# Other estimates in the planner that lays the order of a 2-layer hybrid decoder step

## The chip, the cores and the metric

The kernel runs on 8 cores of one Trainium2 chip. Every core runs the same program: one prompt sequence of 2048 tokens and 16 sample sequences of 8 tokens (together 128 tokens), with the same weights. No data goes from core to core. The metric is the device time in microseconds of the slowest core.

## The reference, cut to what matters

Each of the two layers is `h = h + W_out(sum of three gated branches of RMSNorm(h))`, then `h = h + W2 relu(W1 RMSNorm(h))^2`.

```
proj = rms_norm(h) @ w_in          # 1024 x 7696: q, k, v, gates, pool input, u, v
branch_a = (rms_norm(GLA(q, k, v, g_log, state)) * silu(g_out)) @ w_br_a
branch_b = pool_mix(xp, history) @ w_br_b          # windows 2, 4, 8, 16
branch_c = (gelu(u) * (tril(W_s) gelu(v) + b)) @ w_br_c
h = h + (ga * branch_a + gb * branch_b + gc * branch_c) @ w_out
h = h + (relu(rms_norm(h) @ w_ff1) ** 2) @ w_ff2
```

GLA is gated linear attention with 4 heads, a carried state of 128 x 256 per head, and a decay per token and channel. The prompt starts from a zero state; every sample sequence starts from a state of its own, which is loaded and whose successor is stored. The outputs are the normed activations, the new states, the pooling histories and the spatial-gate rows of the samples.

## The kernel before, in words

**Tiling.** The 2176 tokens of a core are 17 tiles of 128: tile 0 holds the samples, 1 to 16 the prompt. The tiles are grouped in five blocks of 3, 3, 3, 4 and 4 tiles, so that the moving side of a matmul is 384 or 512 wide. Weights pass through a ring of seven slots (`wring`): GpSimd (POOL) issues one transfer for a chunk of 1024 x 512 (2 MB in HBM, turned to bf16 on the way). All other transfers are issued by SyncE (SP): the token tiles `xt` (three buffers), the sample states `Sf` (five buffers) and their stores, the spilled branch results, the results.

**Stages of a layer.** (1) Norm of the tiles (Square, Ln, Exp on ScalarE, the scaling on VectorE, eight transposes on TensorE, a copy to `hn`). (2) The GLA stage: `gla_project`, `gla_gate` and `gla_scan` of each block, and `gla_sample`, which takes 32 steps (a load of `Sf`, a cast on POOL to `Sinb`, two groups of matmuls, two updates on VectorE, a store). The projections of the next block are what fills TensorE between the steps of the scan. (3) `mix_block`: pooling and spatial gating. (4) `gate_block`, (5) `out_block`, (6) `ff1` and `ff2`.

**What sets the order.** The program is not written in the order in which it runs. Each operation is recorded as a node with its engine, the time `occ` in which it holds the engine, a latency `lat` after it, and what it depends on. `lay_out` then places all nodes by list scheduling: in each round it takes, over the five engines, the ready node with the earliest planned start (ties go to the earlier recorded one; on ScalarE a node that needs another activation table is held to start 400 ns later than it could). It also gives each PSUM tile its bank. `schedule` emits the nodes in the order found, with `ORDERS = 1`, so exactly one order is made. On the chip each engine then runs its own instructions strictly in that order, and waits on semaphores where an operand isn't there. The planner's times therefore decide only who stands ahead of whom on each engine, and in which bank; the instructions themselves are the same.

The lines that the change touches are all in `lay_out`. `dma_at` holds, for each of the two issuing queues (index 3 is SP, 4 is POOL), the planned time at which its last transfer has moved. A transfer's time is its bytes over the rate of its queue, stretched while the other queue is planned to be busy, and 2500 ns later it counts as landed. The readiness of a successor is the planned end of a node (with its `lat`: 190 ns on TensorE, 125 on ScalarE, 90 on VectorE, 0 for a transfer) plus 60 ns; only from TensorE to TensorE nothing is added. The 60 ns are also added between two operations of one engine.

`setup`, `rstd_of`, `norm_to_hn` and `vgrp` in `gla_project` are what the first 50 us consist of. Weight chunk 0 (`v0`) is loaded in two halves, `first[0]` and `first[1]`.

Of the kernel before, what the change touches and what calls it, by code (L numbers as in the profile page):

```python
# [146 lines left out]
def build_program():  # L147
# [44 lines left out]
    PE = Eng(nc, nc.tensor, "pe")  # L192
# [54 lines left out]
    def lay_out(seed):  # L247

        rng = np.random.default_rng(seed)
        key_of = [n.rank + a for n, a in zip(nodes, (rng.random(len(nodes)) * 4.0 * (seed > 0)).tolist())]  # L250
        swap = 400.0 if seed == 0 else float(rng.integers(0, 1300))
        engines = (PE, ACT, DVE, SP, POOL)
        num = {id(E): i for i, E in enumerate(engines)}
        free = [0.0] * 5
        ready = [[] for _ in engines]
        bank_at = [0.0] * 8
        bank_of = [None] * 8
        opened = set()
        need = [n.need for n in nodes]
        rdy = [0.0] * len(nodes)  # L260
        kof = {id(b): None for b in tiles_in_order}
        left = {id(b): b.left for b in tiles_in_order}
        last = {id(b): 0.0 for b in tiles_in_order}
        oldest = 0
        aset = None
        dma_at = [0.0] * 5
        order = []
        for n in nodes:
            if need[n.idx] == 0:
                ready[num[id(n.E)]].append(n)  # L270
        for _ in range(len(nodes)):
            while oldest < len(tiles_in_order) and id(tiles_in_order[oldest]) in opened:
                oldest += 1
            best = None
            for e in range(5):
                f = free[e]
                pick = None
                for n in ready[e]:
                    s = rdy[n.idx]
                    if s < f:  # L280
                        s = f
                    if pick is not None and s > pick[0][0] and s > f + 30.0:
                        continue
                    bk = None
                    for b in n.tiles:
                        if kof[id(b)] is None:
                            can = [k for k in b.allowed if bank_of[k] is None]
                            if not can or (len(can) < 2 and b is not tiles_in_order[oldest]):
                                bk = -1
                                break  # L290
                            bk = min(can, key=lambda k: bank_at[k])
                            if bank_at[bk] > s:
                                s = bank_at[bk]
                            break
                    if bk == -1:
                        continue
                    c0 = max(s, f + 30.0)
                    key = key_of[n.idx]
                    if e == 1 and n.aset is not None and n.aset != aset:
                        key += 60  # L300
                        c0 += swap
                    c = (c0, key)
                    if pick is None or c < pick[0]:
                        pick = (c, s, n, bk)
                if pick is not None and (best is None or pick[1] < best[1]):
                    best = pick
            assert best is not None, "no node can be placed"
            _, s, n, bk = best
            e = num[id(n.E)]
            occ = n.occ  # L310
            if e == 1 and n.aset is not None and n.aset != aset:
                occ += 1300.0
                aset = n.aset
            ready[e].remove(n)
            free[e] = s + occ
            fin = s + occ + n.lat
            if n.byts:
                at0 = max(dma_at[e], s + occ)
                other = dma_at[7 - e]
                work = n.byts / (310.0 if e == 3 else 233.0)  # L320
                both = max(0.0, other - at0)
                dma_at[e] = at0 + (both + work - both / 2 if work > both / 2 else work * 2)
                fin = dma_at[e] + 2500.0
            for b in n.tiles:
                i = id(b)
                if kof[i] is None:
                    kof[i] = bk
                    bank_of[bk] = b
                    opened.add(i)
                left[i] -= 1  # L330
                if fin > last[i]:
                    last[i] = fin
                if left[i] == 0:
                    bank_of[kof[i]] = None
                    bank_at[kof[i]] = last[i]
            order.append(n)
            for m in n.succ:
                j = m.idx
                t = fin + 60.0 if e != 0 or m.E is not PE else fin - n.lat
                if t > rdy[j]:  # L340
                    rdy[j] = t
                need[j] -= 1
                if need[j] == 0:
                    ready[num[id(m.E)]].append(m)
        return max(free), order, kof
# [3 lines left out]
    def schedule():  # L349
        seen = set()  # L350
        for n in nodes:
            for b in n.tiles:
                if id(b) not in seen:
                    seen.add(id(b))
                    tiles_in_order.append(b)
        _, order, kof = min((lay_out(seed) for seed in range(ORDERS)), key=lambda r: r[0])
        for b in tiles_in_order:
            b.k = kof[id(b)]
        for n in order:
            n.fn(real(n.reads), real(n.writes), real(n.late))  # L360
# [928 lines left out]
```

How the kernel before makes its waits and increments, by code:

```python
    def wait(self, tok):  # L43
        if tok is None:
            return
        sem, val = tok
        if sem is self.sem and self.name == "pe":
            return
        k = id(sem)
        if self.seen.get(k, 0) >= val:
            return
        self.e.wait_ge(sem, val)
        self.seen[k] = val
# [1 line left out]
    def tok(self, inst):  # L55
        self.cnt += 1
        inst.then_inc(self.sem, 1)
        return (self.sem, self.cnt)
# [311 lines left out]
            def fn(rs, ws, lt):  # L370
                k = self.i % len(self.sems)
                self.i += 1
                sem = self.sems[k]
                if self.cnt[k] > 0:
                    self.E.wait((sem, 16 * self.cnt[k]))
                acquire(self.E, rs, ws)
                for b in after:
                    self.E.wait(b.w)
                self.E.e.dma_start(out=out, in_=in_).then_inc(sem, 16)
                self.cnt[k] += 1
                release((sem, 16 * self.cnt[k]), rs, ws)
# [287 lines left out]
        def fn(rs, ws, lt):  # L669
            acquire(POOL, rs, ws)
            for view, src in todo:
                nc.gpsimd.dma_start(out=view, in_=src).then_inc(slot_sem[k], 16)
                slot_cnt[k] += 1
            release((slot_sem[k], 16 * slot_cnt[k]), rs, ws)
```

## Time and profile before

| what | value |
|---|---|
| median of 3 runs | 2421.77 us (2421.16 to 2514.57) |
| profiled execution | 2417.76 us |
| its span on the slowest core (core 0) | 2416.7 us |
| spans of the 8 cores | 2408.0 to 2416.7 us |
| TensorE busy | 2357.0 us (98%) |
| VectorE, ScalarE, GpSimd busy | 1281.8, 858.8, 124.9 us |
| mean rate of the transfers | 91 GB/s |

A busy TensorE is not one at its peak: the ends of matmuls are modelled. The stages can be told apart in time: the first layer's start and GLA stage run to about 310 us, the other stages of the layer to about 1254 us; the second layer's GLA stage runs to about 1500 us, the rest to the end. "Idle before" in a row is the time that the engine stood still just before the instructions of the row, and behind the arrow stands what ended it.

### The profile page before, as it was taken

To read this page: it belongs to the slowest core of one execution; us is meant where nothing else is said; L and a number is where in the kernel's file an instruction comes from. 1 tells how busy PE (TensorE), PEld (TensorE's weight loads), DVE (VectorE), ACT (ScalarE), POOL (GpSimd) and SP (SyncE) were. 2 spreads that over 40 slices of the span, in tenths; PEclk is the share of its full clock that TensorE was granted. 3 is DMA by queue.
4 is the path that set the end of the run, shared out by engine and by line. 5 is a ranking of instruction groups with operands and counts; after the bars stand their busy time and mean duration, and the time that the engine had idled before them with its cause. 6 is when DMAs were issued, how large, how long until landed. Compare 5 with 4: busy or idle time off the path is not lost.

```text
span 2416.7 us, 40952 instructions; the slowest of 8 cores (2408.0 to 2416.7 us)
## 1 busy us (share of the span) xinstructions
PE 2357.0 (98%) x13666; PEld 1249.5 (52%) x13666; DVE 1281.8 (53%) x2271; ACT 858.8 (36%) x1786; POOL 124.9 (5%) x167
## 2 busy tenths in 40 slices
PE   5999999999999999999999999999999999999998
PEld 3565555546445454545555545455554554545453
DVE  3786774344466443434656866644434744434355
ACT  3876743222233121212356657322222321111133
POOL 2021100000000000000000110000000000000000
PEclk9999999999999999999999999999999999999999
DMA  9553946255283050505272559341824422222112
GB/s 171 139 176 104 181 132 131 72 91 113 70 157 53 1 70 1 70 1 104 85 138 62 154 122 183 107 101 63 138 83 94 107 44 35 36 35 36 18 62 88
DMA packets 177652, 219.19 MB, mean 91 GB/s; under 512 B 13706, under 2 KB 161674, under 8 KB 174344
## 3 DMA queue, kind: packets, MB, share of 16 engines
q0 software_dynamic: 83152, 78.46, 23.8%
q1 hardware_dynamic: 94296, 138.12, 17.9%
q8 instruction: 115, 1.88, 0.3%
q14 instruction: 89, 0.73, 0.1%
HBM read 240.41 MB, written 55.05 MB: 122 GB/s over the span
## 4 chain that ended last, share of the span: by engine, by line
PE 89%; ACT 3%; DMA 3%; DVE 2%; issue 2%; POOL 0%; DVEq 0%; ACTq 0%; SPq 0%; POOLq 0%
PE ps L452 88%; PE ps L465 1%; DMA wring<-w_in 1%; ACT L415 1%; DMA xt<-xp 1%; DMA gla_s<-Sf 1%; DVE Sf L426 0%; ACT rsg L415 0%; DVE hx L426 0%; ACT go L415 0%; DMA Sf<-sgla 0%; DVE U L426 0%; DVE tmp L426 0%; DMA pool_s<-xptok 0%; DVE xn L426 0%
## 5 line engine op out<-in xcount | busy, mean ns | idle before, releaser
L452 PE MATMUL ps<-hn,wring 128*128 128x384 bf16 (+1 forms) x6400 | 1248.5, 348 | 2.6 <-ACT rsg L415 1.1
L452 PEld LDWEIGHTS ps<-hn,wring 128*128 128x128 bf16 x6400 | 623.4, 98 | 538.6 <-issue 7.9
L452 PE MATMUL ps<-wring,a 128*128 128x512 bf16 x2176 | 477.5, 379 | 0.2 <-DVE a L423 0.2
L415 ACT ACTIVATE rl<-ps 128x384 f32<-128x384 f32 (+1 forms) x320 | 170.6, 533 | 644.3 <-PE ps L452 538.2
L423 DVE TENSOR_TENSOR h<-h,ps 128x512 f32<-128x512 f32 x340 | 233.1, 687 | 257.1 <-PE ps L452 256.4
L452 PEld LDWEIGHTS ps<-wring,a 128*128 128x128 bf16 x2176 | 212.6, 98 | 253.1 <-issue 0.7
L423 DVE TENSOR_TENSOR a<-rl 128x384 bf16<-128x384 f32 (+1 forms) x320 | 195.6, 612 | 277.8 <-ACT rl L415 272.8
L415 ACT ACTIVATE sg<-ps 128x384 f32<-128x384 f32 (+1 forms) x240 | 128.1, 534 | 445.3 <-PE ps L452 313.4
L452 PE MATMUL ps<-wring,hn 128*128 128x512 bf16 (+1 forms) x952 | 192.7, 353 | 12.3 <-DMA wring<-w_in 10.8
L423 DVE TENSOR_TENSOR tmp<-sg,ps 128x384 f32<-128x384 f32 (+1 forms) x160 | 97.2, 608 | 155.2 <-ACT sg L415 81.5
L452 PE MATMUL ps<-OBs,wring 128*128 128x384 bf16 (+1 forms) x640 | 143.9, 347 | 0.0
L423 DVE TENSOR_TENSOR acc<-sg,ps 128x384 f32<-128x384 f32 (+1 forms) x80 | 48.6, 608 | 174.1 <-PE ps L452 169.1
L452 PEld LDWEIGHTS ps<-wring,hn 128*128 128x128 bf16 x952 | 92.0, 99 | 90.1 <-issue 16.5
L452 PE MATMUL ps<-H4s,wring 128*128 128x384 bf16 (+1 forms) x640 | 130.7, 347 | 0.0
L452 PE MATMUL ps<-wring,mg 128*128 128x512 bf16 x544 | 120.3, 379 | 0.0
L426 DVE SCALAR_TENSOR_TENSOR tmp<-ps,vec_t,rsg 128x256 f32<-128x256 f32 x136 | 62.6, 478 | 55.3 <-ACT rsg L415 53.7
L452 PEld LDWEIGHTS ps<-H4s,wring 128*128 128x128 bf16 x640 | 62.6, 98 | 55.4
L452 PEld LDWEIGHTS ps<-OBs,wring 128*128 128x128 bf16 x640 | 62.6, 98 | 55.0
L452 PEld LDWEIGHTS ps<-wring,mg 128*128 128x128 bf16 x544 | 52.6, 98 | 60.4
L672 POOL DMA_DIRECT2D wring<-w_ff x32 | 28.0, 875 | 1060.8 <-PE ps L452 1059.1
L415 ACT ACT_TABLE_LOAD x49 | 62.9, 1283 | 34.3 <-PE ps L452 32.1
L426 DVE SCALAR_TENSOR_TENSOR U<-U,eblP,ps 128x256 f32<-128x256 f32 x128 | 56.3, 475 | 20.2 <-PE ps L452 19.2
(141 smaller groups left out, 1751.3 us busy)
## 6 DMA issues: line engine op xcount, KB each, us to landing
wring<-w_ff POOLq DMA_DIRECT2D x32, 1024.0 KB, 14.8
wring<-w_in POOLq DMA_DIRECT2D x29, 1024.0 KB, 16.3
Sf<-sgla SPq DMA_DIRECT2D x64, 256.0 KB, 3.8
gla_s<-Sf SPq DMA_DIRECT2D x64, 256.0 KB, 3.2
H4s<-H_d SPq DMA_DIRECT2D x12, 768.0 KB, 5.9
OBs<-OB_d SPq DMA_DIRECT2D x12, 768.0 KB, 5.0
h_d<-h SPq DMA_DIRECT2D x17, 512.0 KB, 3.2
h<-h_d SPq DMA_DIRECT2D x17, 512.0 KB, 8.1
```

The lines of the kernel that those rows point to most:

```text
L415: op(ACT, lambda: nc.scalar.activation(out=now(out), in_=now(in_), func=func, **kw), reads, writes, occ, 125.0, SETS.get(func))
L423: op(E, lambda: E.e.tensor_tensor(out=now(out), in0=now(in0), in1=now(in1), op=alu), reads, writes, occ, 90.0)
L426: op(DVE, lambda: nc.vector.scalar_tensor_tensor(out=now(out), in0=now(in0), scalar=scalar, in1=now(in1), op0=op0, op1=op1), reads, writes ...
L452: inst = nc.tensor.matmul(now(m[0]), m[1], m[2], start=m[3], stop=m[4], **kw)
L465: inst = nc.tensor.transpose(now(o), i, ident_ap)
L672: nc.gpsimd.dma_start(out=view, in_=src).then_inc(slot_sem[k], 16)
```

## The change

Three numbers of the planner are replaced. Both queues are planned to be busy until 4000 ns at the outset, instead of free at once. SP's rate goes from 310 to 290 bytes a ns, POOL's from 233 to 245. The addition at a hand-over goes from 60 to 200 ns, between two operations of one engine other than TensorE as well. No instruction is added, removed or altered; what may change is the order on each engine, the banks, and with the order on ScalarE the number of table loads.

```diff
@@ -263,7 +263,7 @@
-        dma_at = [0.0] * 5
+        dma_at = [4000.0] * 5
@@ -317,7 +317,7 @@
                 at0 = max(dma_at[e], s + occ)
                 other = dma_at[7 - e]
-                work = n.byts / (310.0 if e == 3 else 233.0)
+                work = n.byts / (290.0 if e == 3 else 245.0)
                 both = max(0.0, other - at0)
@@ -336,7 +336,7 @@
             for m in n.succ:
                 j = m.idx
-                t = fin + 60.0 if e != 0 or m.E is not PE else fin - n.lat
+                t = fin + 200.0 if e != 0 or m.E is not PE else fin - n.lat
                 if t > rdy[j]:
                     rdy[j] = t
```

## Rows read from the trace of the kernel before

**Rows 1.** The page, part 1: busy time, share and instructions of each engine.
```profile
PE 2357.0 (98%) x13666; PEld 1249.5 (52%) x13666; DVE 1281.8 (53%) x2271; ACT 858.8 (36%) x1786; POOL 124.9 (5%) x167
```

**Rows 2.** Busy time by stage: stretch, length, engines, granted clock, DMA share, GB/s.
```profile
0.00:60.00 60.00, 32.74 (x235) 21.21 (x236) 21.50 (x45) 21.75 (x50) 12.44 (x22) 0.97 1.07 171
60.00:310.00 250.00, 236.19 (x1826) 145.84 (x1825) 191.23 (x418) 189.46 (x404) 31.05 (x41) 0.99 0.65 156
310.00:1254.00 944.00, 943.24 (x5103) 484.09 (x5102) 461.70 (x741) 246.14 (x499) 33.31 (x42) 1.00 0.39 79
1254.00:1500.00 246.00, 235.96 (x1704) 136.53 (x1702) 170.30 (x389) 168.39 (x358) 26.43 (x37) 0.99 0.54 124
1500.00:2417.00 917.00, 908.89 (x4806) 461.82 (x4804) 437.09 (x680) 233.09 (x475) 21.63 (x25) 1.00 0.32 71
```

**Rows 3.** TensorE's waits: for whom, us in total, times, longest.
```profile
PE ps L452 <- DMA wring<-w_in: 10.8, 2, 5.6
```

**Rows 4.** Timeline of TensorE (start, length, what, idle before): its longer gaps.
```profile
28.50 1.91 PE L452 MATMUL ps<-wring,hn 128*128 128x256 bf16 x16 [0.94 <-DVE hn L435]
...
44.32 0.61 PE L465 MATMUL ps<-ident_bf,xn 128*128 128x128 bf16 x8 [2.95 <-DVE xn L426]
...
102.60 0.61 PE L465 MATMUL ps<-ident_bf,xn 128*128 128x128 bf16 x8 [3.04 <-ACT go L415]
...
1448.25 0.25 PE L452 MATMUL ps<-kqS,Sinb 128*128 128x8 bf16 x4 [3.19 <-POOL Sinb L435]
1448.38 3.46 PE L452 MATMUL ps<-hn,wring 128*128 128x512 bf16 x8
```

**Rows 5.** Busy time by stretch, the 4 us behind the gap at 1448 us.
```profile
1448.00:1452.00 4.00, 3.75 (x15) 1.58 (x16) 0.00 (x0) 0.60 (x1) 0.11 (x1) 0.57 1.02 271
```

**Rows 6.** Timeline of the start: norm of tiles 0 to 2, first weights.
```profile
12.17 1.06 ACT L415 ACTIVATE xj<-xt 128x1024 bf16<-128x1024 f32 x1 [3.03 <-DMA xt<-xp]
...
26.50 1.06 PE L465 MATMUL ps<-ident_bf,xn 128*128 128x128 bf16 x8
26.80 0.60 ACT L415 ACTIVATE vS<-ps 128x512 bf16<-128x512 f32 x1 [12.89 <-PE ps L452]
27.30 1.05 ACT L415 ACTIVATE xj<-xt 128x1024 bf16<-128x1024 f32 x1
...
29.13 1.28 DVE L426 SCALAR_TENSOR_TENSOR xn<-xt,ssq,wn 128x1024 bf16<-128x1024 f32 x1 [0.77 <-ACT ssq L415]
```

**Rows 7.** The chain that ended last, in order of time (start, us, what): tile 5's load.
```profile
30.49 9.86 DMA xt<-xp
```

**Rows 8.** Timeline of dense stages: a hand-over from ScalarE, one from TensorE, to VectorE.
```profile
801.60 0.49 ACT L415 ACTIVATE rl<-ps 128x384 f32<-128x384 f32 x1 [0.81 <-PE ps L452]
802.26 0.56 DVE L423 TENSOR_TENSOR a<-rl 128x384 bf16<-128x384 f32 x1 [0.37 <-ACT rl L415]
...
501.69 1.03 PE L452 MATMUL ps<-OBs,wring 128*128 128x512 bf16 x4
...
502.83 0.69 DVE L423 TENSOR_TENSOR tmp<-sg,ps 128x512 f32<-128x512 f32 x1 [1.10 <-PE ps L452]
```

**Rows 9.** ScalarE's groups from 60 to 310 us: table loads (count, busy us, mean ns).
```profile
L415 ACT ACT_TABLE_LOAD x25 | 32.1, 1283 | 13.8 <-PE ps L452 13.2 <-DVE lv L812 0.2
```

**Rows 10.** Timeline of the second GLA stage: a table load and what follows it.
```profile
1342.00 1.28 ACT L415 ACT_TABLE_LOAD   x1
1343.29 0.52 ACT L415 ACTIVATE eb<-lv 128x384 f32<-128x384 f32 x1
```

**Rows 11.** The page, part 6: transfers (count, KB each, median us from issue to landing).
```profile
wring<-w_in POOLq DMA_DIRECT2D x29, 1024.0 KB, 16.3
Sf<-sgla SPq DMA_DIRECT2D x64, 256.0 KB, 3.8
gla_s<-Sf SPq DMA_DIRECT2D x64, 256.0 KB, 3.2
```

**Rows 12.** Timeline of GpSimd: the cast ahead of TensorE's gap at 1448 us.
```profile
1446.87 1.24 POOL L435 CAST Sinb<-Sf 128x512 bf16<-128x512 f32 x1 [6.75 <-DMA Sf<-sgla]
```

## The prediction

> **What bounds the kernel now.** I read the page's busy shares first: TensorE is busy 2357.0 of 2416.7 us [rows 1], so an order can win at most the 59.7 us in which it stands still. The table by stage says where these are [rows 2]: length minus busy time is 27.3 us in the first 60 us, 13.8 from 60 to 310, 0.8 from 310 to 1254, 10.0 from 1254 to 1500, and 8.1 from there on. The reader should see that the two long stretches, 1861 us, hold no idle time but the tail, and that the two GLA stages together hold 23.8 us, spread over small waits. Two waits of TensorE for the halves of the first weights take 10.8 us of the 27.3, the longer one 5.6 [rows 3]. Its timeline gives the other gaps worth a name [rows 4]: one of 3.0 us at 44.3, one of 3.0 at 102.6, one of 3.2 at 1448.3. The last costs more than its length: eight 512-wide matmuls behind it take 3.46 us, and the granted clock of those 4 us is 0.57 [rows 5], a mix of the 1.2 and the 2.4 GHz level, that is 4 x 0.43 = 1.7 us lost. The gaps at 44 and 103 us have the same stretch behind them, so a gap of 3 us costs about 4.9.
>
> **The change part by part.** No instruction is added, so each step is a question of who stands ahead of whom. I worked the planner's first steps out, from the code, with both sets of numbers; where that isn't feasible I bound.
>
> *Transfers from 4000 ns on, other rates: the start.* Planned landings before: x tile 0 4.7 us, first half of the weights 8.5, tile 1 11.9, second half 13.0, tile 2 15.3. After (four microseconds on the outset, 290 and 245 bytes a ns): 8.3, 11.7, 15.9, 16.0, 17.9. What the two queues issue, and when, doesn't change here: none of these waits for a computation. On TensorE the order also stays: transposes of tile 0 (planned 9.5 before, 13.5 after), both halves of v0 for tile 0, then the transposes of tile 1 (15.2 before). On ScalarE it changes. Before: Square of tile 1 ends at 13.1, its Ln and Exp are over at 13.7, and the copy of v0's result (`vS`) is ready at 14.2, so the copy comes after all three. After: Square ends at 17.23 and its Ln is ready 0.325 later, at 17.55; the copy is ready at 17.10 + 0.19 + 0.20 = 17.49 and goes first; then Square of tile 2, ready at 18.09, goes ahead of Exp of tile 1, ready at 18.41. On the chip that copy waits for the second half of the weights until 26.80 [rows 6]. Tile 1's Ln and Exp, which ran at 13 to 14 us behind its Square at 12.17, would be stuck behind it. Adding up: copy to 27.4, Ln 0.2, Square of tile 2 with its read 1.25, Exp 0.2, so the scaling of tile 1 starts at about 29.1 and takes 1.28; its transposes begin at 30.5 instead of 26.50, 4.0 us late. Tile 2's scaling follows at 30.4 instead of 29.13, 1.2 late, and sets free the buffer of tile 5, whose load ran from 30.49 for 9.86 us [rows 7] and ended in the gap at 44.3. So that point moves by 1.2 us. What of the 4.0 is regained: TensorE had 0.94 us of idle time at 28.50, as much again at 32.1, 0.3 at 34.3, and 3.0 at 44.3 [rows 4], which the late work falls into. I take **+1.2 us**; bounds 0 (the copy's lead is 60 ns of planned time, which my sum can miss) and +4.0 (nothing regained).
>
> *The rates later.* A sample state (256 KB) is planned to land after 262 KB / 310 + 2.5 = 3.35 us, then 3.40; the trace has 3.8 and 3.2 [rows 11]. A weight chunk goes from 9.0 + 2.5 to 8.6 + 2.5 us, against 16.3; it is loaded slots ahead, and TensorE waits for one twice only, both times in the start [rows 3]. 0.05 us a step moves an order only by ties: **0**, inside the bounds of the next step. The weights' rate rises, by the way, so transfers of that queue move more bytes a ns, not fewer.
>
> *Hand-overs.* Is 200 nearer to the chip than 60? ScalarE's 384-wide Relu to VectorE's square is 0.66 us from start to start [rows 8]; the planner has 0.380 + 0.125 + 0.060 = 0.565 before and 0.705 after: 95 ns short, then 45 ns long. TensorE's four 512-wide matmuls to VectorE are 1.14 us; the planner has 0.863 + 0.190 + 0.060 = 1.113, then 1.253: 27 ns short, then 113 long. The two sets lie on either side of the chip and about equally far. So the mean quality of the plan hardly moves.
>
> In the dense stages the wait from `ff1` to `ff2` on a 512-wide block is planned as 0.250 + 0.487 + 0.185 + 0.618 + 0.150 = 1.69 us, one group of the next block's `ff1` (1.73 us); after, 2.11 us, two groups. More cover, not less: cost 0, hidden by TensorE's own next groups; the 0.8 us of idle time in 944 [rows 2] is what there is to win. If that cover were gone, every one of the 40 joints would cost about 1.7 us. The 8.1 us of the last stretch [rows 2] are the end, the last tile's scaling and store behind the last matmul, where nothing is left to be reordered: 0.
>
> The GLA stages are where the order is sensitive: VectorE and ScalarE are busy 191 and 189 of 250 us there [rows 2], and several hundred short steps compete. A longer hand-over makes the planner put more projection work between the steps of the scan, which covers waits and uses the fill sooner. The trace has no row for the new order. Bounds: half of the idle time there and of the two clock dips goes, (23.8 + 3.4) / 2 = -13.6 us; or it doubles, +27. Between the ends I take **0**, by the hand-overs measured [rows 8].
>
> Table loads on ScalarE: 25 of 1283 ns from 60 to 310 us [rows 9]. The planner changes tables where the wait for the next step of the set exceeds 400 ns. From one ScalarE step to the next it was 185 and becomes 325 ns, still under; by way of TensorE it was over already. I take 0 more; at most some five, 6.4 us, in ScalarE's 60 us of idle time, so 0 on the path, +6.4 if all of it lies there. In the trace the next activation starts right behind a load, 1342.00 + 1.28 to 1343.29 [rows 10]. The Trainium skill's page "ScalarE: Activation LUTs", section "What ACT_TABLE_LOAD costs", has a drain of about 1380 ns on top, 2.66 us a switch; this case's trace shows none [rows 10]. By the page, five loads would be 13.3 us at worst.
>
> **Sum.** +1.2 + 0 + 0 = +1.2 us on the profiled 2417.76 (1.1 us more than its span). The median shown is 4.0 above that execution, so 2421.8 + 1.2 = **2423 us**.
>
> **Rivals.** (a) *The plan fits better.* The gaps at 102.6 and 1448.3 are filled (2 x 4.9 = 9.8) and a third of the other 17.6 us of the GLA stages goes (5.9): 2423 - 15.7 = 2407. For it: real steps are longer than the old plan's [rows 8]. Against it: the cast ahead of the gap at 1448 us waited for a state's load [rows 12], which the new rates hardly move. (b) *Slower: the sample chain.* A sample's matmuls are placed where the plan has its state cast, and stand at the head of TensorE's queue when it is late, as at 1448.3; each such gap costs 4.9 us. There are 64 steps in the two layers; five more gaps give +24, 2447; from ten on (+49, 2472) the kernel is slower by over 2%. For it: one such gap exists. Against it: 200 ns more per hand-over sets those matmuls later, not sooner. (c) *The order comes out as before*, the edits too small to matter: 2422. Against it: 140 ns are more than the 30 ns by which candidates are told apart, and the start differs by my working. (d) *Gain of the whole idle time* of start and GLA stages, about 51 us, 2371; the first 25 us wait for weights that no order brings sooner.
>
> **How the numbers follow.** My forecast, a change of less than 13.6 us either way (2409 to 2437): 0.66. (a) to 2400: 0.11. (b) from 2437 to 2470: 0.17, over that 0.04. (c) 0.01, (d) 0.01. The range goes from 2406 (rival (a)) to 2450 (idle time of the GLA stages doubled, with the start): it leaves out the further half of (a) and the upper part of (b), just under 0.2. Over or under 2%, which is about what a measurement of this kernel can tell from no change, are 2470 and 2373: faster 0.01, slower 0.04, within 0.95.
>
> **What would show it.** Start: ScalarE has the `vS` copy ahead of tile 1's Ln, tile 1's transposes begin near 30.5 us, and the gap at 44.3 ends near 45.5. Dense stages: still under 2 us idle in 310 to 1254. GLA stages: idle time between 12 and 37 us in sum; a gap of 3 us has a stretch of half clock behind it. Table loads: 49, give or take five. The prediction is wrong if the dense stages show idle time, if there are over five sample gaps like that at 1448, or if TensorE's busy time itself moves by over 10 us.

## The result

The changed kernel took 2405.44 us in the median (lowest 2403.39), the kernel before 2421.18 in the same comparison (lowest 2417.99): a ratio of 0.9935, 95% interval 0.9919 to 0.9951. That is 16 us faster, and 0.6 us under the low end of my range. Executions in which one die ran at a lower clock are left out of the ratios; as some kernels below had many of those, I give each kernel's lowest time beside its ratio.

The slowest core is now core 1, with a span of 2404.7 us. Its busy time by stage answers to [rows 2] (stretch, length, engines, granted clock, DMA share, GB/s):

```profile
0.00:60.00 60.00, 37.18 (x266) 24.22 (x267) 26.52 (x64) 24.95 (x58) 12.46 (x22) 1.00 1.07 174
60.00:310.00 250.00, 237.52 (x1849) 149.35 (x1847) 188.90 (x412) 180.73 (x395) 30.28 (x42) 0.99 0.69 153
310.00:1254.00 944.00, 943.61 (x5121) 485.15 (x5119) 461.55 (x743) 249.96 (x512) 32.11 (x41) 1.00 0.42 80
1254.00:1500.00 246.00, 237.63 (x1696) 137.18 (x1694) 171.96 (x393) 177.46 (x358) 26.87 (x37) 0.99 0.52 125
1500.00:2403.00 903.00, 897.20 (x4744) 455.70 (x4741) 430.31 (x661) 229.64 (x470) 21.61 (x25) 1.00 0.33 71
```

Idle time of TensorE is length minus the first number. The two long stretches hold as little as before; what moved lies in the first 310 us and the second GLA stage. These stretches cut both kernels at the same moment, though, not at the same work. A better cut is an event that both have. The first matmul on the spilled GLA results (`H4s`, gate stage) ends the first part, start and GLA stage of layer 1. The first gate matmul of layer 2 (`glr` with `wgk`) opens its GLA stage, and layer 2's first `H4s` matmul ends it. Core 0 of the kernel before, then of the changed one (instructions, ns min/median/max, first and last start in us):

```profile
L452 PE MATMUL ps<-H4s,wring x320: 326/326/379, 393.5 to 666.7; 128*128 128x384 bf16 x96, 128*128 128x512 bf16 x64
L452 PE MATMUL ps<-glr,wgk_bf x20: 322/326/379, 1233.6 to 1440.8; 128*128 128x384 bf16 x12, 128*128 128x512 bf16 x8
L452 PE MATMUL ps<-H4s,wring x320: 326/326/379, 1577.7 to 1850.9; 128*128 128x384 bf16 x96, 128*128 128x512 bf16 x64
```
```profile
L452 PE MATMUL ps<-H4s,wring x318: 326/326/379, 384.7 to 657.9; 128*128 128x384 bf16 x96, 128*128 128x512 bf16 x63
L452 PE MATMUL ps<-glr,wgk_bf x20: 322/326/427, 1224.2 to 1430.6; 128*128 128x384 bf16 x12, 128*128 128x512 bf16 x8
L452 PE MATMUL ps<-H4s,wring x318: 326/326/379, 1564.2 to 1837.4; 128*128 128x384 bf16 x96, 128*128 128x512 bf16 x63
```

The reader takes the first start of each row. The same three events on all eight cores, as a mean (us):

| | first part | rest of layer 1 | second GLA stage | rest | span |
|---|---|---|---|---|---|
| before | 391.4 | 840.2 | 342.4 | 839.0 | 2413.1 |
| changed | 382.8 | 839.6 | 339.6 | 838.5 | 2400.4 |
| difference | -8.6 | -0.6 | -2.8 | -0.5 | -12.7 |

So two thirds of the gain of this pair of profiles come before the first gate stage, and a fifth from the second GLA stage. The same work (2527 matmuls in the first part) took 40.1 us of idle and 351.5 of busy time on the six cores of the kernel before whose records are whole, then 33.8 and 349.0 on six of the changed one: over a quarter of this gain sits inside "busy". A matmul's modelled end lies some 0.16 us behind the start of the next (326 and 379 ns against a pitch of 163 and 216 for 384 and 512 columns), so waits shorter than that don't show as idle; that they are the hidden part is argued, not shown. It is not the clock: one minus the granted clock, summed over the first part, comes to 1.3 us before and 3.4 changed as a mean of the cores. In the second stage it is 1.5, then 0.6, so up to 0.9 of its 2.8 us can be the clock.

What ends TensorE's idle time in the changed kernel, longest in total first (us in total, times, longest):

```profile
PE ps L452 <- DMA wring<-w_in: 10.2, 2, 5.5
PE ps L465 <- DVE ident_bf L435: 9.4, 1, 9.4
PE ps L465 <- DVE xn L426: 4.4, 4, 2.3
PE ps L452 <- POOL Sinb L435: 3.8, 5, 1.7
```

The wait for the first weights stands nearly as in [rows 3]. The gaps of about 3 us at 44, 103 and 1448 us [rows 4] are gone, and beyond 30 us no core of the changed kernel has a wait over 2.0 us. Those three gaps were core 0's, though: of the other seven cores only core 3 had the one at 1448 (3.2 us), and none a wait of 2.5 us at 44 or 103.

What all cores share is another change. From 30 us to the end of the first part, TensorE's waits for a result of ScalarE fell from 9.4 to 1.9 us as a mean of the cores; those for VectorE went from 5.8 to 6.7, those for a sample's cast (`Sinb`) from 1.6 to 1.8. In the second GLA stage the waits for a cast fell from 2.1 to 0.3 us, all others together rose from 6.1 to 6.9. ScalarE also loads a table 22 times in the first part where it did 26 times, on every core; in the second GLA stage it is 27 times where it was 19.

### The profile page after: what moved, and what is told of

It reads as the page before. It is cut to its first block, busy times and chain, and to the rows that moved or that the text cites. A ratio compares the mean times of both kernels' runs of the same rounds, so it can differ in the third digit from the quotient of the medians.

```text
span 2404.7 us, 40892 instructions; the slowest of 8 cores (2397.4 to 2404.7 us)
## 1 busy us (share of the span) xinstructions
PE 2353.1 (98%) x13666; PEld 1251.6 (52%) x13666; DVE 1279.2 (53%) x2271; ACT 862.7 (36%) x1790; POOL 123.3 (5%) x167
## 4 chain that ended last, share of the span: by engine, by line
PE 93%; DMA 2%; ACT 2%; issue 2%; DVE 1%; POOL 0%; SPq 0%; DVEq 0%; ACTq 0%; POOLq 0%
PE ps L452 91%; PE ps L465 2%; DMA wring<-w_in 1%; DMA gla_s<-Sf 1%; DMA Sf<-sgla 1%; ACT rsg L415 0%; DMA xt<-xp 0%; ACT L415 0%; DVE xn L426 0%; DVE tmp L426 0%; ACT Sb L415 0%; POOL Sinb L435 0%; DVE Sf L426 0%; ACT sqg L415 0%; SPq L379 0%
## 5 line engine op out<-in xcount | busy, mean ns | idle before, releaser
L415 ACT ACT_TABLE_LOAD x53 | 68.0, 1283 | 28.3 <-PE ps L452 23.3
```

The lines of the kernel that those rows point to most:

```text
L415: op(ACT, lambda: nc.scalar.activation(out=now(out), in_=now(in_), func=func, **kw), reads, writes, occ, 125.0, SETS.get(func))
```

## The experiments

All are the kernel before with the numbers of the planner set otherwise. No other line differs, so each diff is a line or two.

### Each edit alone

```diff
# e1_start
-        dma_at = [0.0] * 5
+        dma_at = [4000.0] * 5
# e2_rates
-                work = n.byts / (310.0 if e == 3 else 233.0)
+                work = n.byts / (290.0 if e == 3 else 245.0)
# e3_hop, h120: fin + 200.0, fin + 120.0
-                t = fin + 60.0 if e != 0 or m.E is not PE else fin - n.lat
+                t = fin + 200.0 if e != 0 or m.E is not PE else fin - n.lat
```

**e1_start.** 

> Only the outset of both queues at 4000 ns; rates 310/233 and hand-over 60 as before. Theory A (the longer hand-over is what gains, by filling the small waits of the GLA stages): time within 3 us of before, ratio 0.999 to 1.001. Theory B (any other order is a new draw; the gain was luck of the draw): anywhere within 8 us of before, ratio 0.997 to 1.003. Theory C (the truer start gains): 3 to 8 us faster, all of it before 120 us.

Measured: lowest 2419.03, ratio 1.0013 (0.9995 to 1.0031). First part 395.4 us, second GLA stage 342.0. Nothing gained; theory C falls.

**e2_rates.** 

> Only the rates, 290 for SP and 245 for GpSimd. Theory A: within 3 us of before. Theory B: within 8 us of before, either sign; its order differs from before in nearly half as many places as the full change's, so a draw has room to show. Theory C: as before.

Measured: lowest 2424.13, ratio 1.0024 (1.0015 to 1.0033). First part 399.3 us, second GLA stage 341.8. Slower, by more than theory A allowed.

**e3_hop.** 

> Only the hand-over, 200 ns. Theory A: 9 to 15 us faster than before, ratio 0.994 to 0.9965, with the idle time of TensorE from 120 to 390 us down by about 6 us and the second GLA stage shorter by 2 to 3. Theory B: not tied to the full change's gain, within 8 us of before, either sign. Theory C: 5 to 9 us faster, the start's part missing.

Measured: lowest 2414.22, ratio 0.9977 (0.9967 to 0.9986). First part 392.6 us, second GLA stage 339.9. The only edit that gains by itself, but a third of the whole: less than theory A said.

**h120.** 

> Only the hand-over, 120 ns, which by the hand-overs measured in the dense stages lies nearest to the chip. Theory A in its form that the fit counts (nearest to the chip is best): at least the gain of 200 ns, 9 to 18 us faster. Theory A in its form that slack counts (more is safer): about half of the gain, 4 to 7 us. Theory B: within 8 us of before, either sign.

Measured: lowest 2418.03, ratio 0.9994 (0.9984 to 1.0003). First part 396.4 us, second GLA stage 340.0. The value nearest to the hand-overs measured is not the best; less slack gains less, by neither form's numbers.

Alone, the changes of the three ratios (+0.0013, +0.0024, -0.0023) add up to a ratio of 1.0014; together the edits make 0.9935. So either two of them need each other, or each order is partly a draw.

### The same estimates with other ties

A random amount of up to 4 is added to each node's rank, which only shuffles neighbours that could start equally early. `swap` stays at 400.

```diff
-        swap = 400.0 if seed == 0 else float(rng.integers(0, 1300))
+        swap = 400.0
-        _, order, kof = min((lay_out(seed) for seed in range(ORDERS)), key=lambda r: r[0])
+        _, order, kof = min((lay_out(seed) for seed in (1,)), key=lambda r: r[0])
```

**s1_before.** 

> The estimates of before, with a random amount of up to 4 added to each node's rank (first draw): the same model of the chip, other ties among neighbours. Theory A (a longer hand-over gains by itself): this stays with before, 2416 to 2427. Theory B (each order is a draw): anywhere from 2405 to 2435.

Measured: lowest 2421.69, ratio 1.0045 (1.0007 to 1.0083). First part 399.2 us, second GLA stage 342.7.

**s2_before.** 

> As the last, second draw. Theory A: 2416 to 2427. Theory B: 2405 to 2435, and not near the first draw.

Measured: lowest 2428.13, ratio 1.0038 (1.0023 to 1.0053). First part 402.7 us, second GLA stage 343.0. The waits of its slowest core from 60 to 390 us show a part of what a bad draw is made of, one wait of 8.7 us for a sample's cast (on the mean of the cores the first part has 7.9 us of such waits, where the kernel before has 1.6):

```profile
PE ps L452 <- POOL Sinb L435: 11.0, 5, 8.7
```

**s1_after.** 

> The estimates of the changed kernel with the same first draw of ties. Theory A: faster than the first draw with the estimates of before by 5 to 16 us, so 2402 to 2418. Theory B: 2405 to 2435, with no tie to which estimates made it.

Measured: lowest 2410.47, ratio 0.9964 (0.9947 to 0.9981). First part 389.6 us, second GLA stage 337.8.

**s2_after.** 

> The estimates of the changed kernel with the second draw of ties. Theory A: 5 to 16 us faster than the second draw with the estimates of before. Theory B: 2405 to 2435, either side of it.

Measured: lowest 2407.66, ratio 0.9952 (0.9929 to 0.9974). First part 388.6 us, second GLA stage 337.0.

Both theories hold a part. In each draw the changed estimates are faster than those of before, by 11 and 20 us (theory A), and with the same estimates the three draws, the undrawn kernels included, differ by 3 to 10 us (theory B).

### Which edits have to go together

**s1_hop** (hand-over 200 alone, first draw). 

> Hand-over 200 alone, first draw of ties. So far: the time from the start to the first gate matmul of layer 1 (mean of the cores; the start and first GLA stage) was 391, 399, 403 us in three draws with the estimates of before, 383, 390, 389 with all three edits, 393 with the hand-over alone; the second GLA stage was 342 to 343 in all five kernels with a hand-over of 60 ns and 337 to 340 in all with more. Theory A1 (the hand-over gains in both stages, and the other two edits add nothing): first part 384 to 393, second stage 337 to 340, total 2406 to 2416. Theory A2 (the hand-over gains only in the second stage; start and rates are needed for the first): first part 393 to 403, second stage 337 to 340, total 2413 to 2425.

Measured: lowest 2414.39, ratio 1.0000 (0.9964 to 1.0036). First part 395.0 us, second GLA stage 343.0. Cores 0 and 1 of that profile were granted 0.985 and 0.984 of the clock, the others 0.994 to 0.998; on those six the first part took 389.2 us and the second stage 342.7, where the kernel before has 391.0 and 342.5 on the same cores.

**s2_hop** (second draw). 

> As the last, second draw of ties. A1: first part 384 to 393, second stage 337 to 340, total 2406 to 2416. A2: first part 393 to 403, total 2413 to 2425.

Measured: lowest 2425.97, ratio 1.0029 (1.0018 to 1.0040). First part 400.0 us, second GLA stage 343.5. A1 and A2 both fall: in neither draw does a longer hand-over by itself shorten the second stage. Its waits from 1220 to 1560 us, on its slowest core, hold one of 7.2 us for a sample's cast:

```profile
PE ps L452 <- POOL Sinb L435: 7.4, 2, 7.2
```

**s0_sr** (outset and rates, hand-over 60). 

> Outset at 4000 ns and rates 290/245 together, hand-over 60 as before, no draw of ties. A1: nothing gained: first part 391 to 403, second stage 342 to 343, total 2417 to 2432. A2: the first part alone gains, 383 to 391, second stage 342 to 343, total 2408 to 2417.

Measured: lowest 2425.10, ratio 1.0024 (1.0007 to 1.0041). First part 399.3 us, second GLA stage 342.4. A2 falls. This program turned out to be e2_rates: with the new rates, the 4000 ns change no instruction's place and no wait on any engine. The two show what a repetition is worth: ratios of 1.0024 both times. The same holds with the hand-over at 200: rates and hand-over without the outset give exactly the order and the waits of the changed kernel. The 4000 ns are thus no part of the gain.

**a_pe.** The 200 ns only towards TensorE:

```diff
-                t = fin + 60.0 if e != 0 or m.E is not PE else fin - n.lat
+                t = fin + (200.0 if m.E is PE else 60.0) if e != 0 or m.E is not PE else fin - n.lat
```

> All edits, but the 200 ns only where the successor runs on TensorE; 60 between the other engines and on one engine. If the gain comes from TensorE's steps being set later behind their operands: second GLA stage 337 to 340. If it comes from the order on ScalarE and VectorE: second stage 342 to 343.

Measured: lowest 2418.81, ratio 1.0032 (0.9989 to 1.0075). First part 398.5 us, second GLA stage 343.3; without cores 0 and 1, whose granted clock was 0.983 and 0.984 here, 393.0 and 342.9. No gain. It speaks for the order on the other engines, and against slack towards TensorE as the whole cause, but one order doesn't settle it.

**r_sp** (hand-over 200, rates 290 and 233). 

> Hand-over 200 and SP's rate 290; GpSimd's rate 233 and the outset 0 as before. If it is SP's slower rate that has to go with the hand-over: the gain of the whole change, 2402 to 2413. If it is GpSimd's: like the hand-over alone, 2414 to 2430. If the whole change's order is one lucky point: anywhere from 2405 to 2431.

Measured: lowest 2409.46, ratio 0.9933 (0.9904 to 0.9962). First part 387.7 us, second GLA stage 340.1.

**r_pl** (hand-over 200, rates 310 and 245). 

> Hand-over 200 and GpSimd's rate 245; SP's rate 310 and the outset 0 as before. If SP's rate is what counts: 2414 to 2430. If GpSimd's: 2402 to 2413. Luck: anywhere from 2405 to 2431.

Measured: lowest 2418.94, ratio 0.9963 (0.9925 to 1.0002). First part 396.4 us, second GLA stage 339.8. Of the two rates SP's is the one that adds to the hand-over in these orders: r_sp has over half of the gain by its lowest time (all of it by its ratio), r_pl none beyond it. Neither order is the changed kernel's.

### A region or a point

**n_after** (outset 3500, rates 285 and 250, hand-over 190). 

> Neighbours of the changed numbers: outset 3500, rates 285 and 250, hand-over 190. TensorE's order differs from the changed kernel's in as many places as the kernel before does. If the region is good: 2402 to 2414, first part 383 to 391 us, second GLA stage 337 to 340. If it was one lucky point: 2414 to 2431, first part 391 to 403.

Measured: lowest 2417.48, ratio 0.9961 (0.9924 to 0.9998). First part 398.0 us, second GLA stage 340.9. By the expectation this is the lucky point, not a good region: the first part's gain is lost by a small step, and about half of the second stage's is kept.

**a_h300** (all edits, hand-over 300). 

> All edits, with the hand-over at 300 ns, far over what the chip shows. If slack in the plan is what gains: 2395 to 2409. If the fit to the chip is: worse than the change, 2410 to 2425. Luck: anywhere from 2405 to 2431.

Measured: lowest 2413.95, ratio 0.9974 (0.9926 to 1.0022). First part 395.2 us, second GLA stage 337.5. This misses the range that was given for slack as the cause (2395 to 2409) and lies in the one for the fit to the chip. With two or three times the hand-overs that [rows 8] show (155 and 87 ns), it is still 4 us under the kernel before, and near the mean of the orders at 190 to 300 ns below.

### Each layer by itself

The changed rates and hand-over are used for the nodes of one layer alone; the number of nodes at which layer 2 begins is kept in `cut`.

```diff
-                work = n.byts / (310.0 if e == 3 else 233.0)
+                work = n.byts / ((290.0 if n.idx < cut[0] else 310.0) if e == 3 else (245.0 if n.idx < cut[0] else 233.0))
-                t = fin + 60.0 if e != 0 or m.E is not PE else fin - n.lat
+                t = fin + (200.0 if n.idx < cut[0] else 60.0) if e != 0 or m.E is not PE else fin - n.lat
```

**l1_only.** 

> New rates and hand-over for the nodes of layer 1 only; TensorE's order is the changed kernel's up to the end of layer 1. If the two GLA stages gain apart from each other: first part 383 us as in the changed kernel, second GLA stage 342 to 343 as before, in all 9 to 10 us faster than before. If the gain hangs on the whole order: no more than 5 us.

Measured: lowest 2406.68, ratio 0.9946 (0.9927 to 0.9966). First part 382.0 us, second GLA stage 343.1, as expected; the gain is 11 us by the lowest times and 13 by the ratio, against the 9 to 10 expected. On core 0 (the same three events as above):

```profile
L452 PE MATMUL ps<-H4s,wring x320: 326/326/379, 381.5 to 654.7; 128*128 128x384 bf16 x96, 128*128 128x512 bf16 x64
L452 PE MATMUL ps<-glr,wgk_bf x20: 322/326/379, 1221.1 to 1430.4; 128*128 128x384 bf16 x12, 128*128 128x512 bf16 x8
L452 PE MATMUL ps<-H4s,wring x320: 326/326/379, 1564.2 to 1837.4; 128*128 128x384 bf16 x96, 128*128 128x512 bf16 x64
```

**l2_only.** 

> New rates and hand-over for the nodes of layer 2 only; TensorE's order is that of before up to the end of layer 1. If the stages gain apart: first part 391 us as before, second GLA stage 339 to 340, in all 2 to 4 us faster than before. If not: as before or slower.

Measured: lowest 2414.57, ratio 0.9986 (0.9972 to 0.9999). First part 391.5 us, second GLA stage 339.4: as expected.

```profile
L452 PE MATMUL ps<-H4s,wring x320: 326/326/379, 388.5 to 661.7; 128*128 128x384 bf16 x96, 128*128 128x512 bf16 x64
L452 PE MATMUL ps<-glr,wgk_bf x20: 322/326/379, 1228.6 to 1435.3; 128*128 128x384 bf16 x12, 128*128 128x512 bf16 x8
L452 PE MATMUL ps<-H4s,wring x320: 326/326/379, 1569.0 to 1842.2; 128*128 128x384 bf16 x96, 128*128 128x512 bf16 x64
```

First starts again: the length from the second row to the third is 343.1 us in l1_only and 340.4 in l2_only. The stages gain apart: what is won in the first part is carried through the 840 us of dense work unchanged.

### All orders together

Whole-kernel orders by their lowest time, those mixed by layer or by kind of hand-over left out:

| hand-over | orders | lowest times, us | mean, spread (one deviation) |
|---|---|---|---|
| 60 ns | 5 | 2418.0, 2419.0, 2421.7, 2424.1, 2428.1 | 2422.2, 4.1 |
| 190 to 300 ns | 10 | 2403.4, 2407.7, 2409.5, 2410.5, 2414.0, 2414.2, 2414.4, 2417.5, 2418.9, 2426.0 | 2413.6, 6.4 |

h120, with 120 ns and 2418.0, lies between the groups and is in neither. The means lie 8.6 us apart, with an error of 2.7 (root of 4.1 x 4.1 / 5 + 6.4 x 6.4 / 10). That is not the worth of the hand-over as such: seven of the ten orders in the lower row have a changed rate too, of the five in the upper row only one. The draws of ties have the two apart (lowest times, us):

| ties | estimates of before | hand-over 200 alone | all edits |
|---|---|---|---|
| as recorded | 2418.0 | 2414.2 | 2403.4 |
| first draw | 2421.7 | 2414.4 | 2410.5 |
| second draw | 2428.1 | 2426.0 | 2407.7 |

The hand-over alone gains 3.8, 7.3 and 2.2 us, 4.4 as a mean; the rates on top of it gain 10.8, 3.9 and 18.3, 11.0 as a mean. All edits gained in each draw, and most of the gain comes with the rates beside the hand-over. These lowest times come from different comparisons, in which the kernel before itself had 2416.5 to 2419.1. Whether rates near 290 and 245 are worth this in other orders stays open: n_after, with 285 and 250, has 2417.

The table loads are a rival that no run tested. The four shortest first parts (382.0, 382.8, 387.7 and 388.6 us in l1_only, the changed kernel, r_sp and s2_after) are the four with 22 loads there. But r_pl has 23 and takes 396.4, s1_after has 30 and takes 389.6, and the second GLA stage gained with eight loads more.

## Why the prediction was wrong

**The step that failed** is "Hand-overs", with the sentence "So the mean quality of the plan hardly moves", and the GLA term taken as 0 from it; with it the rates, taken as 0 because 0.05 us "moves an order only by ties". In place of 0, the first part measured -8.6 us, start included, and the second GLA stage -2.8. By the draws, the longer hand-over alone is worth some 4 us of a gain, and the rates some 11 once they stand beside it; without it they cost 6 us in the one order tried (e2_rates).

The readings behind the step stand [rows 8], and they hold where the gain lies too. In the GLA stages of the kernel before, a matmul that had waited for a 128x256 scaling on VectorE began 0.621 us behind the scaling's start (median of 74 such waits on the eight cores). The planner has 0.402 + 0.090 + 0.060 = 0.552 and then 0.692: 69 ns short, then 71 long. The inference from them was wrong: with errors of equal size and other sign, the orders were not equally good. A reason can be argued, not shown. Where the plan has an operand too early, its reader stands at the head of an engine's queue and that engine waits. Where the plan has it too late, other work that was ready goes first, and that costs nothing while there is fill. a_pe and a_h300 don't bear it out as the whole cause: slack towards TensorE alone gained nothing, and more slack did not gain more. What in the new order took ScalarE's waits away stays open.

**The bound.** The forecast had 13.6 us as the most that is won, by halving the idle time; the low end of the range, 2406, was rival (a)'s. The idle time of the two stages did not halve, 23.9 to 20.9 us on the slowest core; over a quarter of the first part's gain came from inside TensorE's busy time, which I had taken as fixed ("an order can win at most the 59.7 us in which it stands still"). On the slowest cores busy time went from 2357.0 to 2353.1.

**The start** was forecast at +1.2 us. The order on ScalarE did change where I said, in part: the copy of the first weights' result comes ahead of tile 1's Exp, behind its Ln. In the kernel before (core 0), the load of tile 4 into tile 1's buffer and the matmuls on the second half of the weights:

```profile
15.37 0.33 SPq L379 DMA_DIRECT2D xt<-xp  x1
24.84 1.86 PE L452 MATMUL ps<-wring,hn 128*128 128x256 bf16 x8 [5.14 <-DMA wring<-w_in]
```

Timeline of the changed kernel's core 1:

```profile
22.47 1.87 PE L452 MATMUL ps<-wring,hn 128*128 128x256 bf16 x8 [4.69 <-DMA wring<-w_in]
24.44 0.60 ACT L415 ACTIVATE vS<-ps 128x512 bf16<-128x512 f32 x1 [10.72 <-PE ps L452]
24.93 0.19 ACT L415 ACTIVATE ssq<-ssq 128x1 f32<-128x1 f32 x1
25.23 1.28 DVE L426 SCALAR_TENSOR_TENSOR xn<-xt,ssq,wn 128x1024 bf16<-128x1024 f32 x1 [10.18 <-ACT ssq L415]
26.59 0.33 SPq L379 DMA_DIRECT2D xt<-xp  x1
26.66 1.01 PE L465 MATMUL ps<-ident_bf,xn 128*128 128x128 bf16 x8 [2.32 <-DVE xn L426]
28.45 1.01 PE L465 MATMUL ps<-ident_bf,xn 128*128 128x128 bf16 x8 [0.79 <-DVE xn L426]
```

VectorE waited 10.18 us for that one Exp. Tile 1's transposes begin 4.2 us behind the second weights' matmuls instead of 1.7 [rows 6], 2.5 us late where I had 4.0; tile 2's follow at once. The loss was more than made up: idle time of the first 60 us, mean of the cores, fell from 24.8 to 23.7 us, so the term was +1.2 in the forecast and -1.1 measured.

What made it up is, by all that the runs show, a transfer that the forecast left out. Tile 4's load waits for tile 1's scaling, so it went out at 26.7 us instead of 15.5 (means of the cores), behind the second half of the first weights and no longer beside it. The matmuls on that half began at 22.5 us instead of 24.1. The other kernels agree: where the load went out at 26.5 us or later these matmuls began at 22.4 to 23.3 us (nine kernels), where it went out by 16.5 us at 24.0 to 24.5 (eight; the three of the second draw, which begin on the first half only at 24.6 us, are left out). So weights did come sooner by an order, against what rival (d) says. My cause was wrong too: this order needs no 4000 ns. All nine kernels have SP's rate at 285 or 290, e2_rates with a hand-over of 60 ns among them.

**Rates**, taken as 0: ties are enough. e2_rates cost 6 us by its lowest time, and without SP's rate (r_pl) no more is left of the gain than the hand-over's own.

**Dense stages**: under 1 us idle, as forecast; the rest of layer 1 is 0.6 us shorter. **Table loads**: 53 on the slowest core, within 49 give or take five. From 60 to 310 us there are 20 where there were 25 [rows 9]; each still takes 1283 ns. **Rival (a)** came nearest, with its 2407 against 2405.4 measured, at a chance of 0.11, and its reason, "real steps are longer than the old plan's", was the better one. That its number fits is partly luck: it prices two gaps at 9.8 us that stood on one and on two of the eight cores. **Rival (b)**, the sample chain, is part of what makes a draw bad, as s2_before and s2_hop show. In the first part it was not what this change did; in the second GLA stage the waits for a cast are what fell.

## What to carry to other kernels

Equal errors of a planner's estimates in the two directions need not cost the same: here the longer hand-over gained in all three draws, 2 to 7 us alone. That longer is safer in general is not shown; 300 ns did no better than 200. Estimates act together, too, so one edit alone can cost what it gains beside another, as the rates did. A new order with the same estimates moved this kernel by 3 to 10 us, so a number of the planner is judged over several orders (ties shuffled) against the same draws, by stages cut at common events, and the best order is then kept for itself. An edit of a planner is compared by the order that it emits first: here one of the three did nothing beside the other two.

## What the runs showed that was not expected

A gap of 3 us is not needed for the lower clock. In the changed kernel no wait between 105 and 120 us is over 1.2 us, on any core, yet all eight were granted half the clock for 6.8 us from 110 to 113 us on, the lower of the two levels, 1.2 GHz. TensorE of core 1, then the two stretches (columns as in the table by stage):

```profile
108.67 0.61 PE L465 MATMUL ps<-ident_bf,xn 128*128 128x128 bf16 x8 [0.94 <-DVE hn L435]
110.46 0.61 PE L465 MATMUL ps<-ident_bf,xn 128*128 128x128 bf16 x8 [1.19 <-DVE hn L435]
112.01 0.38 PE L452 MATMUL ps<-v,ktok 128*128 128x256 bf16 x2 [0.94 <-DVE hn L435]
113.51 0.59 PE L452 MATMUL ps<-sqg,ones_bf 128*128 128x256 bf16 x2 [1.13 <-DVE U L426]
114.82 1.01 PE L465 MATMUL ps<-ident_bf,xn 128*128 128x128 bf16 x8 [0.72 <-DVE xn L426]
```
```profile
105.00:112.00 7.00, 3.94 (x39) 2.65 (x37) 5.53 (x6) 3.23 (x10) 0.00 (x0) 1.00 0.49 139
112.00:120.00 8.00, 5.96 (x45) 3.93 (x46) 5.68 (x12) 7.15 (x14) 1.88 (x2) 0.57 0.68 144
```

TensorE was busy for 3.94 of 7 us before the clock fell; eight transposes take 0.61 us ahead of it and 1.01 in it. So a run of small waits can come before the lower clock as one long wait does, and the changed kernel is faster with it. An upper bound of what it costs is 8 x 0.43 = 3.4 us on every core. The kernel before had it already: cores 2, 4, 5 and 6 were granted half the clock for 3.4 us from 1266 to 1274 us on, and none of the waits ahead of it is over 0.8 us there. The other way round, its core 6 waited 2.05 us at 271.9 us, and the clock stayed up.
